# Decode attention of a hybrid decoder step: one pair's transposes and values between the chunks of the next pair, and four tokens of a page to a partition

### What does this kernel compute?

```python
def _sample_layer(x, c, ck, cv, cki, s_conv, s_ffn, page_table, lp):
    ...
    sc = _index_scores(qi, wi, ki_all)
    causal = jnp.arange(L, dtype=jnp.int32)[None, None, :] <= pos[None, :, None]
    n_sel = min(TOPK_MAX, L // 4)
    _, idx = lax.top_k(jnp.where(causal, sc, -jnp.inf), n_sel)
    ...
    k_sel = jnp.where(in_past, ck[phys, off].astype(k.dtype), k[bidx, nidx])
    v_sel = jnp.where(in_past, cv[phys, off].astype(v.dtype), v[bidx, nidx])
    o = _sparse_attend(q, k_sel, v_sel, valid)

def _sparse_attend(q, k_sel, v_sel, valid):
    ...
    logits = jnp.where(valid[:, :, None, None, :], logits, -jnp.inf)
    p = jax.nn.softmax(logits, axis=-1)
    o = jnp.einsum('btkgj,btjkd->btkgd', p.astype(v_sel.dtype), v_sel)

def _merge(conv_o, attn_o, lp):
    o = _rmsnorm(attn_o, lp['g_o']).reshape(B, T, D_ATTN)
    return jnp.dot(jnp.concatenate([conv_o, o], axis=-1), lp['w_out'])
```

### Which lines change?

The tail of a pair is spread among the chunks of the next pair: its transposes stand one part to a chunk, its values after the last chunk's logits, its norm, root and result rows later still; two more PSUM banks are used for the last but one pair. The maximum is taken chunk by chunk. The exponential's table is loaded ahead by a dummy instruction. A page of 128 tokens lands as 32 partitions of four tokens (4 KB in a row) instead of 128 partitions of one token (1 KB), and the bias is permuted to that order.

```diff
...
         s_stn, s_end, s_kio = After(s_wide[8], 96), After(s_wide[9], 80), After(s_wide[10], 80)
         block = ctx.enter_context(nc.Block())
 
+        def o_bank(q):
+            return 2 if q == DQ - 2 else 0
+
+        def r_bank(q):
+            return 3 if q == DQ - 2 else 1
+
         def slot_of(par, j):
 
             return j if j else GT * par
...
                 pg = four[k % 4]
                 eng.dma_start(dst(k), cache[0, bass.ds(pg, 1)].rearrange(
                     "a s g d -> s (a g d)" if len(cache.shape) == 5 else "a s d -> s (a d)")).then_inc(s, 16)
+
+        def quad_of(eng, dst, cache, b, p0, s):
+
+            at0 = b * PAGES + p0
+            _, four = nc.values_load_multi_w_load_instructions(
+                ptab[0:1, at0:at0 + 4], [eng.engine], min_val=0, max_val=POOL - 1,
+                skip_runtime_bounds_check_because="the table holds pages of the pool and the transfer checks its own bounds")
+            for k in (0, 2, 1, 3):
+                eng.dma_start(dst[32 * k:32 * k + 32], cache[0, bass.ds(four[k], 1)].rearrange(
+                    "a (p t) g d -> p (a t g d)", t=4)).then_inc(s, 16)
 
         def part_of(t):
 
...
                 if n == 6:
                     sp.wait_ge(s_pv, 32)
                 q, ch, s = n // 8, n % 8 // 2, n % 2
-                pages_of(sp, lambda k: k_slot(n)[:, k, :], cache_k, 2 * q + s, 4 * ch, 4, s_kp[n % 8])
+                quad_of(sp, k_slot(n).rearrange("p t d -> p (t d)"), cache_k, 2 * q + s, 4 * ch, s_kp[n % 8])
 
             for n in range(8):
                 ada(Tally(U_ADB + 8 * n), 0, 16 + n, lambda m: taken(Tally(U_OUT).index(m) - 4) if n == 0 and m < 4
...
                 for part in range(4):
                     w(pool, s_dv, 4 * (q - 1) + part + 1 if q else 0)
                     for s in range(2):
-                        pages_of(pool, lambda k: Vp[:, s, 4 * part + k, :], cache_v, 2 * q + s, 4 * part, 4, s_vp[2 * part + s])
+                        quad_of(pool, Vp[:, s, 4 * part:4 * part + 4, :].rearrange("p t d -> p (t d)"), cache_v, 2 * q + s, 4 * part,
+                                s_vp[2 * part + s])
             with pool.Fori(0, 8) as i:
                 lo(Tally(U_OUT, i, 4), 0, 4)
             lo(Tally(U_FFN), 0, 4)
...
                 if u >= 8 and u % 8 == 3:
                     o_root(u // 8 - 1)
 
-            def key_out(c):
-
-                for s in range(2):
-                    n = 2 * c + s
-                    act.wait_ge(s_ktt, 2 * n + 2)
-                    w(act, s_dl, c - 1)
-                    A.activation(KTd[:, c % 2, s, 1, :], bank(3), ACT.Copy).then_inc(s_kta, 1)
+            def key_out(c, s):
+
+                n = 2 * c + s
+                act.wait_ge(s_ktt, 2 * n + 2)
+                w(act, s_dl, c - 1)
+                A.activation(KTd[:, c % 2, s, 1, :], bank(3), ACT.Copy).then_inc(s_kta, 1)
 
             def d_exp(q):
                 l = 5 * (q % 2)
...
                 A.activation(Pd[:, PAST:PADK], bank(1, 128, 0, NS), ACT.Exp, bias=small[:, 4, 0:1],
                              accum_out=small[:, 5, l + 1:l + 2]).then_inc(s_dx, 1)
 
+            def exp_table():
+                A.activation(dum[:, :], eps[:, 0:1], ACT.Exp)
+
             def d_root(q):
                 act.wait_ge(s_dos, q + 1)
                 A.activation(small[:, 5, 4:5], small[:, 5, 3:4], ACT.Sqrt, bias=eps[:, 0:1], scale=1.0 / HD).then_inc(s_dosq, 1)
-            key_out(0)
-            key_out(1)
+            for c in range(2):
+                for s in range(2):
+                    key_out(c, s)
             o_squares(3, 0)
             o_squares(3, 1)
             o_root(3)
+            exp_table()
             for q in range(DQ):
                 for c in (2, 3, 4):
-                    if CH * q + c < CH * DQ:
-                        key_out(CH * q + c)
+                    for s in range(2):
+                        if CH * q + c < CH * DQ:
+                            key_out(CH * q + c, s)
+                if q + 1 < DQ:
+                    key_out(CH * q + 5, 0)
                 d_exp(q)
                 if q + 1 < DQ:
-                    key_out(CH * q + 5)
-                else:
-                    hi(Tally(U_OUT), 0, 2)
-                d_root(q)
+                    key_out(CH * q + 5, 1)
+                if q:
+                    d_root(q - 1)
+                if q + 1 < DQ:
+                    exp_table()
+            hi(Tally(U_OUT), 0, 2)
+            d_root(DQ - 1)
 
 
             for k in range(KT):
...
                     o_tr(s // 8 - 1, s % 8 - 5)
 
 
...
             def own_rows(q, s, g):
                 return qD[:, 2 * q + s, 4 * g:4 * g + 4, :].rearrange("p h t -> p (h t)")
...
                         r = 32 * (2 * s + g)
                         ins = mm(ps_all[r:r + 32, 4 + ch, :], own_rows(q, s, g), KTd[:, c % 2, s, g, :], start=False, stop=True)
                 if ch == CH - 1:
-                    w(pe, s_doe, q)
+                    w(pe, s_dpe, 5 * q - 1)
                     mm(bank(1, 128, 0, NS), pick, biasD[:, PAST:PADK], start=True, stop=False)
                     for s in range(2):
                         for g in range(2):
...
                             ins = mm(ps_all[r:r + 32, 1, 0:NS], own_rows(q, s, g), kT[:, g, SEQ:T], start=False, stop=True)
                 ins.then_inc(s_dl, 1)
 
-            def d_transpose(q):
+            def d_transpose(q, part):
 
                 pe.wait_ge(s_dx, q + 1)
-                w(pe, s_dn, q)
-                for part in range(5):
-                    w(pe, s_dpe, 5 * q + part - 1)
-                    for k in range(4 * part, min(4 * part + 4, PAGES + 1)):
-                        r, a = (128 if k < PAGES else NS), k % 4 * 128
-                        ins = tr(bank(part % 2, r, a, a + 128), Pd[:, k * 128:k * 128 + r], ident)
-                    ins.then_inc(s_dp, 1)
+                if part > 1:
+                    pe.wait_ge(s_dpe, 5 * q + part - 1)
+                elif q < DQ - 1:
+                    w(pe, s_doe if part else s_dos, q)
+                for k in range(4 * part, min(4 * part + 4, PAGES + 1)):
+                    r, a = (128 if k < PAGES else NS), k % 4 * 128
+                    ins = tr(bank(part % 2, r, a, a + 128), Pd[:, k * 128:k * 128 + r], ident)
+                ins.then_inc(s_dp, 1)
 
             def d_values(q):
                 pe.wait_ge(s_dpe, 5 * q + 5)
...
                         for g in range(2):
                             a = 32 * (2 * s + g)
                             v = Vp[:, s, k, g * 128:g * 128 + 128] if k < PAGES else vNat[0:NS, 4, g * 128:g * 128 + 128]
-                            ins = mm(ps_all[a:a + 32, 0, 0:128], PTd[0:r, k, a:a + 32], v, start=(k == 0), stop=(k == PAGES))
+                            ins = mm(ps_all[a:a + 32, o_bank(q), 0:128], PTd[0:r, k, a:a + 32], v, start=(k == 0), stop=(k == PAGES))
                     if k % 4 == 3 and k < PAGES - 1:
                         ins.then_inc(s_dv, 1)
                 ins.then_inc(s_dv, 1)
 
             def d_rows(q):
                 pe.wait_ge(s_dn, q + 1)
-                tr(bank(1, 128, 0, 128), Osb[:, 0:128], ident).then_inc(s_dot, 1)
+                tr(bank(r_bank(q), 128, 0, 128), Osb[:, 0:128], ident).then_inc(s_dot, 1)
             pe.wait_ge(s_pe, 32)
-            key_tr(0)
-            key_tr(1)
+            for c in range(2):
+                for s in range(2):
+                    key_tr(c, s)
             pe.wait_ge(s_bias, 2)
             pe.wait_ge(s_os, 4)
             for q in range(DQ):
                 for ch in range(CH):
                     if q == 0 and ch == CH - 1:
                         pe.wait_ge(s_oe, 8)
+                    if q and ch == CH - 1:
+                        d_transpose(q - 1, 4)
                     d_logits(q, ch)
                     c = CH * q + ch + 2
                     if c < CH * DQ:
-                        key_tr(c)
+                        key_tr(c, 0)
+                    if q and ch < CH - 1:
+                        d_transpose(q - 1, ch)
+                    if q and ch == CH - 1:
+                        d_values(q - 1)
+                    if c < CH * DQ:
+                        key_tr(c, 1)
                     if q == 0 and ch < 2:
                         o_tr(3, ch)
-                    if ch == 0 and q:
-                        d_rows(q - 1)
-                d_transpose(q)
-                d_values(q)
+                    if q >= 2 and ch == 0:
+                        d_rows(q - 2)
+                    if q and ch == 2:
+                        d_transpose(q - 1, 3)
+            for part in range(4):
+                d_transpose(DQ - 1, part)
+            d_rows(DQ - 2)
+            d_transpose(DQ - 1, 4)
+            d_values(DQ - 1)
             d_rows(DQ - 1)
 
 
...
             def sample_mask():
 
                 link(TS(b8[:, :], scD[:, PAST:NEW], TAKEN_LIM, BLOCKED, ALU.is_ge, ALU.mult))
```

(115 more changed lines are left out.)

### What did one profiled run look like?

One profiled execution on the slowest core, in us unless ns is written; L12 is line 12 of the kernel. 1 busy time (PEld: TensorE's weight loads), 2 busy tenths in 40 slices (PEclk: granted clock), 3 DMA queues, 4 the chain that ended last, 5 costly groups with the idle time before them and its releaser, 6 DMA issues.

```text
span 2890.3 us, 51984 instructions
## 1 busy us (share of the span) xinstructions
PE 2715.7 (94%) x19888; PEld 2471.6 (86%) x19888; DVE 1971.4 (68%) x2793; ACT 1184.4 (41%) x2223; POOL 1690.9 (59%) x1974
## 2 busy tenths in 40 slices
PE   5897999999989779998999999999999999999998
PEld 2595588889964549997999999999999988999998
DVE  2426699996867543226777777777777765677896
ACT  2313323332115432215555555555555555444432
POOL 0143354443330064446777777777777777888893
PEclk9899999999979989998999999999999999999999
DMA  9722255652258683442244333433334345534534
GB/s 347 266 74 74 70 181 169 184 169 74 72 180 297 204 267 107 123 136 74 73 126 122 120 117 111 132 112 118 120 116 132 112 145 149 146 102 137 146 121 144
DMA packets 534799, 409.60 MB, mean 142 GB/s; under 512 B 31928, under 2 KB 482132, under 8 KB 533972
## 3 DMA queue, kind: packets, MB, share of 16 engines
q1 hardware_dynamic: 508482, 363.25, 41.3%
q10 hardware_dynamic: 17387, 24.04, 2.7%
q0 software_dynamic: 8704, 19.27, 2.2%
HBM read 372.69 MB, written 34.50 MB: 141 GB/s over the span
## 4 chain that ended last, share of the span: by engine, by line
PE 75%; DVE 12%; POOL 5%; DMA 3%; issue 3%; ACT 2%; SPq 0%; ACTq 0%; DVEq 0%; POOLq 0%
PE ps L2218 32%; PE ps L1574 21%; PE ps L2167 8%; POOL wlo L1011 4%; PE ps L2180 2%; PE ps L1608 2%; DMA raw<-in_w_ada 2%; DVE yb L2497 1%; DVE ye L2500 1%; PE ps L1629 1%; DVE prod L2481 1%; DVE scP L2394 1%; PE ps L1816 1%; PE ps L2018 1%; PE ps L1772 1%
## 5 line engine op out<-in xcount | busy, mean ns | idle before, releaser
L1011 POOL TENSOR_TENSOR wlo<-raw,whi 128x256 fp32r<-128x256 f32 x992 | 960.1, 998 | 288.2 <-ACT whi L1394 287.4
L962 POOL TENSOR_TENSOR wlo<-raw,whi 128x256 fp32r<-128x256 f32 (+1 forms) x424 | 359.2, 877 | 467.2 <-ACT whi L1061 467.1
L1394 ACT ACTIVATE whi<-raw 128x512 fp32r<-128x512 f32 x620 | 387.4, 629 | 446.0 <-PE ps L2218 206.7
L1574 PE MATMUL ps<-XH,whi 128*128 128x288 f32 (+1 forms) x1760 | 391.6, 304 | 14.6 <-POOL wlo L962 8.7
L2218 PE MATMUL ps<-XH,whi 128*128 128x288 f32 x1344 | 397.6, 296 | 6.4 <-POOL wlo L1011 6.4
L2218 PE MATMUL ps<-XH,wlo 128*128 128x288 f32 x1344 | 397.6, 296 | 0.0
L2218 PE MATMUL ps<-XL,whi 128*128 128x288 f32 x1344 | 397.6, 296 | 0.0
L2218 PE MATMUL ps<-x1R,whi 128*128 128x288 f32 x1344 | 396.3, 295 | 0.0
L1574 PE MATMUL ps<-XL,whi 128*128 128x288 f32 (+1 forms) x1760 | 378.6, 296 | 0.0
L1574 PE MATMUL ps<-XH,wlo 128*128 128x288 f32 (+1 forms) x1760 | 378.0, 296 | 0.0
L2167 PE MATMUL ps<-fH,whi 128*128 128x288 f32 x1120 | 335.4, 299 | 25.5 <-POOL wlo L1011 17.5
(11 more groups left out here) (418 smaller groups left out, 5584.0 us busy)
## 6 DMA issues: line engine op xcount, KB each, us to landing
raw<-in_w_up SPq DMA_DIRECT2D x176, 512.0 KB, 4.1
raw<-in_w_ada SPq DMA_DIRECT2D x152, 512.0 KB, 4.8
raw<-in_w_down SPq DMA_DIRECT2D x160, 256.0 KB, 3.7
raw<-in_w_in SPq DMA_DIRECT2D x68, 512.0 KB, 5.8
Vp<-in_cache_v POOLq DMA_DIRECT2D x128, 128.0 KB, 4.0
raw<-in_w_out SPq DMA_DIRECT2D x32, 512.0 KB, 4.0
fR<-f_far ACTq DMA_DIRECT2D x28, 576.0 KB, 5.1
f_far<-four SPq DMA_DIRECT2D x40, 288.0 KB, 2.7
```

Source lines behind the costliest of these rows:

```text
L962: last = G.tensor_tensor(l[:, a:a + width // 4], raw_of(u, m)[:, a:a + width // 4], h[:, a:a + width // 4].bitcast(F32), ALU.subtract)
L1011: last = G.tensor_tensor(lp[:, a:a + 256], src[:, a:a + 256], hp[:, a:a + 256].bitcast(F32), ALU.subtract)
L1394: A.activation(w_half(whi, i, p, h), form_of(p)[:, h * 512:h * 512 + 512], ACT.Copy).then_inc(s_hi, 1)
L1574: ins = mm(dst[:, t, :], wt, x(k0 + k, t), start=st, stop=sp_)
```

### How long did it take before?

| | |
|---|---|
| time, median of 3 | 2890.55 us (2887.62 to 2891.82) |
| profiled execution, its time and its span | 2892.03 us, 2890.3 us |
| PE, PEld, DVE, ACT, POOL busy | 94%, 86%, 68%, 41%, 59% |
| decode attention, first logits to first product of the output projection | 970.71 us to 1094.85 us |
| start of the four pairs' logits on TensorE | 970.71, 1006.13, 1035.09, 1063.65 us |
| chain that ended last | PE 75%, DVE 12%, POOL 5%, DMA 3%, issue 3% |

### What happened to the run time?

Slower: a run takes 0.51% more time than it did.

The changed kernel takes 2906.54 us (median of 7 runs, 2897.61 to 2910.31) against 2890.40 us before (7 runs). The ratio is 1.0051, with a 95% interval of 1.0036 to 1.0066: slower by about 15 us by the ratio, 16.1 us between the two medians. The forecast was 2880 us, within 2868 to 2892 us.

What follows compares the result with a forecast made beforehand. TensorE was taken to set the pace: 10 + 11 - 2 = 19 us less. Single-buffered value loads cut this to between about 2 and 14, taken as 10 us less: 2880 us, range 2868 to 2892.

Steps and rivals of the forecast that it cites:

- about 2 us of gain: Decode attention, last pair waiting for value loads: whole gain falls to about 2 us at an unchanged issue price.
- halves the issue: Value page loads on GpSimd: a quarter as many rows of 4 KB might halve the issue, leaving about 14 us gain.
- the middle: Whole kernel: 10 us less, taken between about 2 us and about 14 us of gain.
- the sum: TensorE's work in decode attention: first pair's tail 10, middle pairs 11, last pair minus 2, so 19 us less.
- The order: Decode attention, a pair's transposes and values between the next pair's chunks: 19 us less by TensorE alone.
- 10 had been estimated: First pair's tail, before the second pair's first logits: some 15 us shrinks to about 5, so 10 less.
- 23 had been estimated: Each of the two middle pairs on TensorE: 23 us instead of 28.6, about 3 us of waits included; 11 us less.
- about 33 estimated: Last pair: takes in the tail before it, hides its 5.13 us exponential wait, comes out about 2 us longer.
- the supply of values: Single-buffered value loads, started once the pair before is multiplied: may not allow 19 us; gain about 2 to 14 us.
- 22.3 us of issue for one pair: GpSimd's value page issue: 28.6 us a pair less 6.3 us of waiting, about 22.3 us; a page lands 4.0 us later.
- The rival for the slower side: Value pages on 32 partitions land later, values' chain grows 2 us a pair: about 2897 us; chance of slower 0.09.
- One reading of the profile: Last pair's values before the change: 5.50 us instead of 3.70, probably held by late value page loads.

### Why was the prediction wrong?

**The main cause of the outcome is the new layout of the pages, which the prediction took for a possible gain.** It expected about 2 us of gain if the issue of the value pages kept its price, and then: "if the new layout, a quarter as many rows of 4 KB, halves the issue, about 14 us remain. I take the middle, 10 us less" (the middle of 2 and 14 would be 8). The issue was not halved: four value pages take 2.22 us to issue instead of 2.29. In exchange the transfers became slower. With the queues full the kernel moved 245 GB/s instead of 336, and over the attention a value page landed 9.2 us after its issue instead of 4.2. Put back to one token a partition, with the rest of the change kept, the kernel took 2889.9 us against 2906.5; with the new layout alone in the kernel before it took 2908.9 us against 2890.4. So the layout costs 17 to 18 us.

**Most of that is in where the rows land.** With the same rows of 4 KB on every fourth partition and a bias that took 2.52 us, the kernel took 2886.7 us, and with the queues full the rate was 349 GB/s. With 32 neighbours and a bias of 2.04 us it took 2900.2 us, 13.5 us more. With every second partition of one half the rate was 272 GB/s and the time 2897.2 us. The Trainium skill, "SBUF — State Buffer", section "Door 1: The DMA port swizzle", says that a transfer's rate depends on how many of 16 ports its partitions reach, and that 64 neighbours reach no more of them than 32 do. The traces agree in direction: half the partitions, however spread, stay well below the full spread. They do not show ports, and 245 and 272 are not the same number.

**Part of it lies ahead of the attention, where the prediction did not look.** From the issue of the first value page to the bias, 138.1 to 140.8 us passed in the four profiles whose transfers each reached only one half of the partitions, and 133.6 to 137.4 us in the seven others; TensorE waited 10.2 to 12.1 us there for weights that are loaded at the same time, and 5.9 to 9.7 us in the others. That the slower pages hold these weights up fits, but no run shows it by itself.

**The permuted bias, which the sum left out, costs about 3 us.** It took VectorE 5.45 us instead of 1.22, just before the first key evictions, and from its start to the first logits 12.87 us passed instead of 10.07. With contiguous writes and strided reads it took 2.04 us, and the 10.07 us were back. The kernel then took 2900.2 us instead of 2906.5, but the intervals of these two times overlap. The diff shows the permutation, and the prediction gave it no price.

**The order is worth more than was estimated, 26 us instead of 19.** With the values of the first pair used for all four, so that nothing is reloaded, the overlapped kernel took 2862.7 us and the kernel before 2888.9 us. The second pair started 10.5 us earlier after the first, where 10 had been estimated. Later pairs followed each other every 21.3 us, where 23 had been estimated with 3 us of waits; TensorE was busy 19.9 of the 21.3. The last pair up to the projection took 30.5 us, where 31.2 had been measured before and about 33 estimated.

**That the supply of values takes the gain back was right as a mechanism; that the net came out near was luck.** The prediction had derived 22.3 us of issue for one pair and a gain of about 2 us at an unchanged price. With the old layout the overlapped kernel took 2889.9 us, 0.9992 of before (0.9978 to 1.0006). But behind this stand 26 us for the order instead of 19, and 27 us (2889.9 - 2862.7) that the reload takes back instead of 17: two errors that cancel. The prediction let only the last pair wait. With the old layout and the overlap the last pair took 49.0 us up to the projection instead of 30.5 without reload, and the third pair's stretch 30.3 instead of 21.3: the second pair's values stand in it, and without waits they would follow the first pair's after 21.3 us, less than the 22.3 us of issue. The issue of the last pair's pages ran from 1065.65 to 1089.26 us, and TensorE waited 11.9 us for them. With the issue of the last two pairs shared between GpSimd and SyncE, on the layout of every fourth partition, the kernel took 2882.5 us, 0.9971 of before (0.9959 to 0.9984), which is faster than either kernel. With one issuer on that layout it had taken 2886.7 us (0.9967 to 0.9999 of before); the two intervals overlap, so how much of the 27 us is the price of issuing and how much the transfer itself is not settled.

**The rival for the slower side had the right cause and too small a price.** It had pages on 32 partitions landing later, the values' chain 2 us longer for each pair, and 2897 us. They landed 5 us later, and with the bias and the time lost ahead of the attention it was 2906.5 us.

**One reading of the profile was wrong.** The last values took 5.50 us instead of 3.70, and the prediction put this down to late pages. Without any reload they took 5.71 us. TensorE's granted clock in that stretch was 0.68 on the mean, after a wait of 5.13 us and 0.50 before (1.2 of 2.4 GHz); in the middle pairs it was 1.00. It did no harm to the sum.

### What carries over to other kernels?

Where transfers fill the queues, look at which partitions one transfer writes before making its rows longer: here 32 neighbours cost about a quarter of the rate (245 GB/s instead of 336), and every fourth partition cost nothing. An overlap that brings two uses of a single buffer closer is worth no more than the refill allows; work out the issue and landing of the refill between the two uses first, for every pair of uses and not for the last alone, and test it with a run that doesn't refill at all. A layout change must be charged for every table that has to follow it, and for the loads that share the queues with it; if the stride of a table can be chosen, put it on the reading side.

### What did the runs show of the hardware?

- With the queues full, loads of 128 KB pages ran at 330 to 336 GB/s onto 128 partitions (rows of 1 KB), at 349 GB/s onto every fourth partition (rows of 4 KB), at 272 GB/s onto every second partition of one half, and at 245 to 254 GB/s onto 32 neighbours, though successive transfers went to different halves.
- The price of issuing a page from GpSimd hardly depends on its number of rows: 2.29 us for four pages of 128 rows, 2.22 us for four pages of 32.
- VectorE's conversion of 64x2048 values to bf16 took 1.22 us plain, 2.04 us with reads 16 bytes apart, 2.52 us (in four instructions) with reads 16 and writes 8 bytes apart, and 5.45 us with writes 256 bytes apart.
- At a lower granted clock (0.68 on the mean) the same 128 small products took 5.50 us instead of 3.70 us at 1.00, without any row showing a wait.
